# A two-layer diffusion backbone: host-side weight layout, sums of four steps, paired modulation pieces, and a re-dealt final norm

## The edit

Weights (`w_ada`, `w_in`, `w_out`, `w_ffn1/3/2`) are laid out on the host so that what one load brings to a partition is contiguous in memory. The sums of the attention are issued four steps at a time, or from two in a slot without V products. Modulation pieces go in pairs into one bank, with one copy and one turn for both, and `w_ada` loads are no longer tied to the attention's order on GpSimd. The context taps move from GpSimd to VectorE: latents and context lie in one buffer with a gap, and the second segment of layer 0 is 1295 wide. Three `AB` items come first in the mix stage. The last tile's FFN norm is scaled piecewise under the next tile's up product; layer 1's first root moves one tile ahead. The final norm's scaling is shared: ScalarE multiplies by the gain and GpSimd by the root for 8, 8, 4 and 3 chunks of the tiles, VectorE does the other 0, 0, 4 and 5; its sums on TensorE move behind up products, and the last tile is stored in four parts.

```diff
 LA = 2
-SLOT, S_COST, PV_COST, SUM_COST, TURN_COST = 10, 2, 2, 1, 2
 NE = 10
 SCALE_AT, NORM_AT, ROOT_AT, LAST_AT = (14, 11), (18, 15), (20, 17), (22, 26)
 CTX_LATER = 6
 TAPS_AT = ((4, 6, 7, 9, 10, 12, 13), (4, 5, 6, 8, 9, 14, 15, 16))
 TAPS_FIRST = (0, 1, 2, 3, 5, 8, 11)
-PTAP_EVERY = 4
+GAP = 15
 NARROW_L = 1
 
 
@@ -139,17 +138,20 @@
 
 NWA = 3
 MODS0 = 4
-MOD_AT = ((6, 11), (6,))
+MOD_TILES = (0, 2, 4, 5, 7, 8, 11, 13, 14, 16)
+MOD_AT = (6, 9)
 P2_AT = ((), (), (), (), (), (0, 1), (2, 3), (4, 5, 6, 7))
 NWP = INW // 256
 NEXT_AT = ((0, 1, 2), (3, 4, 5), (6, 7))
+LATE_AT = ((0, 1), (2, 3, 4), (5, 6, 7), ())
+END_DVE = (0, 0, 4, 5)
...
         if ends:
             sums(len(open_sums))
         elif open_sums:
-            fits = (SLOT - cost - TURN_COST) // SUM_COST
             held = open_sums[0][1] == 0 and tn and ki < 6 and open_sums[0][0] == tn
-            n = min(fits, len(open_sums), 4)
-            if n >= 2 and not held:
-                sums(n)
+            idle = out[-1][0] == "S"
+            if (len(open_sums) >= 4 or (idle and len(open_sums) >= 2)) and not held:
+                sums(min(4, len(open_sums)))
...
-        if l == 0 and ki - 3 in MOD_AT[tn % 2] and turns:
-            emit(("MODT", turns.pop(0)))
-        if l == 0 and ki in MOD_AT[tn % 2] and len(att_tiles(l)[tn][2]) > NCB and mods < 2 * NPIECE - MODS0:
+        if l == 0 and tn in MOD_TILES and ki == MOD_AT[1] + 3:
+            emit(("MODT", (MODS0 + mods) // 2 - 1))
+        if l == 0 and tn in MOD_TILES and ki in MOD_AT:
             emit(("MOD", MODS0 + mods))
-            turns.append(MODS0 + mods)
             mods += 1
         if (ki in TAPS_AT[l] or (l == 0 and tn == 0 and ki in TAPS_FIRST)) and taps < len(taps_dve(l)):
             out.append(("TAP", taps))
             taps += 1
-        if k % PTAP_EVERY == 1 and ptaps < len(taps_pool(l)):
-            out.append(("PTAP", ptaps))
-            ptaps += 1
...
-def conv_segs():
-    return [(0, 1024), (1024, 1024)]
+def conv_segs(l):
+
+    return [(0, 1024), (1024, 1024 + (GAP + NC if l < DEPTH - 1 else 0))]
...
+    early = (0, 2, 4)
+    out.extend(("AB", b) for b in early)
...
-            u = ps.open(("mod", i), bank)
+            first = i % 2 == 0
+            if first:
+                ps.open(("mod", i // 2), bank)
+            u = ps[("mod", i // 2)]
             w.wait_ge(a_silu_c.sem, a_silu_c.after(0))
             if i < MODS0:
                 w.wait_ge(ld_wa0[i].sem, ld_wa0[i].after(0))
@@ -586,16 +588,17 @@
             w.wait_ge(u.emptied, u.before)
             for k in range(KD):
                 for g in range(4):
-                    ins = e.matmul(u.ap[32 * g:32 * g + 32, 0:128], lhsT=sc_bf[:, k, :], rhs=wa_buf(i)[:, k, g * 128:(g + 1) * 128], start=(k == 0), stop=(k == KD - 1), tile_position=(0, 32 * g))
-            ins.then_inc(u.filled, 1)
-
-        def mod_turn(i, bank):
-
-            m = ps[("mod", i)]
-            u = ps.open(("modt", i), bank, emptiers=2)
+                    ins = e.matmul(u.ap[32 * g:32 * g + 32, 0:128], lhsT=sc_bf[:, k, 2:34] if first else sc_bf[:, k, 0:32], rhs=wa_buf(i)[:, k, g * 128:(g + 1) * 128], start=(first and k == 0), stop=(not first and k == KD - 1), tile_position=(0, 32 * g))
+            if not first:
+                ins.then_inc(u.filled, 1)
...
+            def last_sum(i):
+                u = ps.open(("fnorm", i), up_t[0] % 4)
+                up_t[0] += 1
+                if i < len(LAT) - 1:
+                    w.wait_ge(a_square.sem, a_square.after(n_norm(DEPTH, 0, 0) + i))
+                w.wait_ge(u.emptied, u.before)
+                for k in range(KD):
+                    if i == len(LAT) - 1:
+                        w.wait_ge(a_square_end.sem, a_square_end.after(k))
+                    ins = e.matmul(u.ap, lhsT=ones_bf, rhs=sqF[i % 2][:, k, :], start=(k == 0), stop=(k == KD - 1))
+                ins.then_inc(u.filled, 1)
...
+            def last_gain(i):
+
+                for k in range(END_DVE[i], KD):
+                    e.activation(out=XR[i][:, k, :], in_=XR[i][:, k, :], func=AF.Copy, scale=vT[:, DEPTH * VROWS + k:DEPTH * VROWS + k + 1]).then_inc(*a_gain.one())
 
             def last_squares(i):
                 t0, W = LAT[i]
                 for m in range(KD):
+                    if i == len(LAT) - 1 and m == 6:
+                        last_root(i - 1)
                     o = ps[("down", l, len(GROUPS) - 1, i, m)]
                     w.wait_ge(o.emptied, o.after)
                     ins = e.activation(out=sqF[i % 2][:, m, :], in_=XR[i][:, m, :], func=AF.Square)
-                ins.then_inc(*a_square.one())
...
+                            elif i == 2:
+                                norm_root(l + 1, 0, 0, rstdn, rstdn)
                             elif i == 3:
-                                if jj == 0:
-                                    norm_root(l + 1, 0, 0, rstdn, rstdn)
                                 for k in NEXT_AT[jj]:
                                     norm_shift1(l + 1, 0, 0, 0, tmp1, hTs[0], k)
+                        if (gi, i) == (0, 1):
+                            for k in LATE_AT[jj]:
+                                p2_shift(len(FT[l]) - 1, k)
                 if up == (0, 0):
                     norm_root(l, 1, FT[l][-1], log2, rstd2)
-                    for k in range(KD):
-                        p2_shift(len(FT[l]) - 1, k)
+                if last and up and up[0] == len(GROUPS) - 1 and up[1] >= 2:
+                    last_root(up[1] - 2)
+                    last_gain(up[1] - 2)
                 if last and down and down[0] == len(GROUPS) - 1:
                     last_squares(down[1])
-                    if down[1]:
-                        last_root(down[1] - 1)
+                    if down[1] == len(LAT) - 2:
+                        last_gain(down[1])
             if last:
                 last_root(len(LAT) - 1)
...
-                if up == (0, 0):
-                    tp = FT[l][-1]
-                    u = ps[("wout", l, tp, KD - 1)]
-                    w.wait_ge(u.emptied, u.after)
-                    norm_scale(l, 1, tp, XR[tp], rstd2, tmp2)
+                        if (gi, i) == (0, 1):
+                            tp = FT[l][-1]
+                            for k in LATE_AT[jj]:
+                                w.wait_ge(ps[("wout", l, tp, k)].emptied, ps[("wout", l, tp, k)].after)
+                                norm_scale1(l, 1, tp, XR[tp], rstd2, tmp2, k)
                 if down:
...
-            e.dma_start(out=wa_buf(i), in_=w_ada_d[l, :, pc * 512:(pc + 1) * 512].rearrange("(k p) n -> p k n", p=128)).then_inc(*landed.one())
+            e.dma_start(out=wa_buf(i), in_=w_ada_d[l, pc].rearrange("p (k n) -> p k n", k=KD)).then_inc(*landed.one())
...
-                for what, arg in att_order(l):
-                    if what == "MOD" and arg + NWA < 2 * NPIECE:
-                        load_wa(arg + NWA)
...
+                for i in range(MODS0 + NWA, 2 * NPIECE):
+                    load_wa(i)
+                u = ps[("mod", NPIECE - 1)]
                 w.wait_ge(u.filled, u.full)
             for k in range(KD):
-                e.dma_start(out=w_out[:, k, :], in_=w_out_d[l, k * 128:(k + 1) * 128, :]).then_inc(*ld_wout.one())
+                e.dma_start(out=w_out[:, k, :], in_=w_out_d[l, :, k * D:(k + 1) * D]).then_inc(*ld_wout.one())
 
 
...
-                e.dma_start(out=w1b[:, :, 0:cw], in_=w1_d[l, :, g0 * 128:g0 * 128 + cw].rearrange("(k p) n -> p k n", p=128)).then_inc(*ld_w1[gi % 2].one())
-                e.dma_start(out=w3b[:, :, 0:cw], in_=w3_d[l, :, g0 * 128:g0 * 128 + cw].rearrange("(k p) n -> p k n", p=128)).then_inc(*ld_w3[gi % 2].one())
-                e.dma_start(out=w2b[:, 0:gn, :], in_=w2_d[l, g0 * 128:g0 * 128 + cw, :].rearrange("(j p) n -> p j n", p=128)).then_inc(*ld_w2[gi % 2].one())
+                if gi:
+                    e.dma_start(out=w1b[:, :, 0:cw], in_=w1_d[l, :, KD * g0 * 128:KD * (g0 * 128 + cw)].rearrange("p (k n) -> p k n", k=KD)).then_inc(*ld_w1[gi % 2].one())
+                e.dma_start(out=w3b[:, :, 0:cw], in_=w3_d[l, :, KD * g0 * 128:KD * (g0 * 128 + cw)].rearrange("p (k n) -> p k n", k=KD)).then_inc(*ld_w3[gi % 2].one())
+                e.dma_start(out=w2b[:, 0:gn, :], in_=w2_d[l, :, g0 * D:(g0 + gn) * D].rearrange("p (j n) -> p j n", j=gn)).then_inc(*ld_w2[gi % 2].one())
+                if gi == 0:
+                    w.wait_ge(a_convsil.sem, a_convsil.after(n_conv(l, len(CONV[l]) - 1)))
+                    e.dma_start(out=w1b[:, :, 0:cw], in_=w1_d[l, :, KD * g0 * 128:KD * (g0 * 128 + cw)].rearrange("p (k n) -> p k n", k=KD)).then_inc(*ld_w1[gi % 2].one())
+
+
+        for i in range(len(LAT)):
+            w.wait_ge(a_rstd.sem, a_rstd.after(n_norm(DEPTH, 0, 0) + i))
+            for k in range(END_DVE[i], KD):
+                w.wait_ge(a_gain.sem, a_gain.after(n_pool(i, k)))
```

(82 more changed lines are left out.)

128 lines of the change are left out of this document (53 added, 75 removed).

## The computation

```
h = rms_norm(x, norm1_g) * (1 + sc1) + sh1      # sc, sh, g: silu(c) @ w_ada + b_ada, lat and ctx
q1,q2,k1,k2,v,uf,uc = split(h @ w_in)
o  = rms_norm((softmax(q1 k1') - lam*softmax(q2 k2')) v) * (1 - lam_init)  # latents see all keys
yf = real(fftn(uf, over tokens and 64 channels)) @ w_f
yc = silu(group_norm(depthwise_conv31(a * sigmoid(gate)) + b)) @ w_pw2     # a, gate = split(uc)
x  = x + g1 * (concat(o, yf, yc) @ w_out)
h2 = rms_norm(x, norm2_g) * (1 + sc2) + sh2
x  = x + g2 * ((silu(h2 @ w1) * (h2 @ w3)) @ w2)
# after both layers: rms_norm(x_latent, final_g)
```

## The kernel as it stood

| what | value |
|---|---|
| median of 3 runs | 2279.48 us |
| profiled execution, its time / span of its slowest core | 2279.38 / 2277.8 us |
| busy: PE / DVE / ACT / POOL | 2101.1 / 1299.2 / 1081.5 / 328.9 us |
| chain that ended last | PE 69%, ACT 15%, issue 7%, DVE 6%, DMA 2% |
| exponentials L1130 | x580, mean 1023 ns |
| taps L1452, 1024 wide | x240, mean 1329 ns |
| POOL tensor_tensor L1625, 512 wide | x64, mean 1272 ns |
| queue q0 (converting loads) | 77456 packets, 73.93 MB, 23.1% of 16 engines |
| queue q1 (plain loads) | 14960 packets, 83.10 MB, 11.3% of 16 engines |

### Profiler output for the unedited kernel

One profiled execution on the slowest core, in us unless ns is written; L12 is line 12 of the kernel. 1 busy time (PEld: TensorE's weight loads), 2 busy tenths in 40 slices (PEclk: granted clock), 3 DMA queues, 4 the chain that ended last, 5 costly groups with the idle time before them and its releaser, 6 DMA issues.

```text
span 2277.8 us, 41778 instructions; the slowest of 8 cores (2269.4 to 2277.8 us)
## 1 busy us (share of the span) xinstructions
PE 2101.1 (92%) x15154; PEld 972.4 (43%) x15154; DVE 1299.2 (57%) x1706; ACT 1081.5 (47%) x1405; POOL 328.9 (14%) x315
## 2 busy tenths in 40 slices
PE   1899888889799999999998999999989899999996
PEld 1345334333344545455444444333334344444442
DVE  1454788887555434444445555888855444434447
ACT  2454888889565111111113658999965511111124
POOL 2232465560200000000001230000010000000000
PEclk8999999999899999999999999999999999999998
DMA  9810856442552130330357202111155213302203
GB/s 176 155 40 17 136 99 105 87 75 55 166 145 33 24 56 1 56 43 1 42 93 177 76 1 52 52 45 44 44 154 153 31 26 56 52 5 42 42 1 148
DMA packets 92613, 159.71 MB, mean 70 GB/s; under 512 B 4544, under 2 KB 73728, under 8 KB 87936
## 3 DMA queue, kind: packets, MB, share of 16 engines
q0 software_dynamic: 77456, 73.93, 23.1%
q1 hardware_dynamic: 14960, 83.10, 11.3%
HBM read 214.00 MB, written 16.95 MB: 101 GB/s over the span
## 4 chain that ended last, share of the span: by engine, by line
PE 69%; ACT 15%; issue 7%; DVE 6%; DMA 2%; POOL 1%; ACTq 0%; DVEq 0%; another core or an unknown queue 0%; POOLq 0%
PE ps L950 27%; PE ps L966 14%; ACT arena L1130 11%; PE ps L643 5%; PE ps L927 5%; PE ps L712 3%; PE ps L674 3%; PE ps L692 3%; PE ps L655 2%; DMA arena<-w_ada 2%; PE ps L666 1%; PE ps L606 1%; PE ps L744 1%; DVE arena L1452 1%; ACT arena L1026 1%
## 5 line engine op out<-in xcount | busy, mean ns | idle before, releaser
L950 PE MATMUL ps<-arena 128*128 128x512 bf16 (+1 forms) x3168 | 659.6, 369 | 10.7 <-ACT arena L1249 10.7
L1130 ACT ACTIVATE arena<-ps 128x1024 bf16<-128x1024 f32 x580 | 555.0, 1023 | 43.5 <-PE ps L692 38.0
L1249 ACT ACTIVATE arena<-ps 128x512 f32<-128x512 f32 (+1 forms) x198 | 113.0, 573 | 787.9 <-PE ps L950 787.8
L950 PEld LDWEIGHTS ps<-arena 128*128 128x128 bf16 x3168 | 310.7, 98 | 350.8 <-issue 18.4
L1548 DVE TENSOR_TENSOR arena<-ps,arena 128x512 bf16<-128x512 f32 (+1 forms) x198 | 130.7, 662 | 499.6 <-PE ps L950 478.2
L712 PE MATMUL ps<-arena 64*128 64x512 bf16 x2296 | 341.8, 382 | 6.0 <-DVE arena L1458 5.8
L966 PE MATMUL ps<-arena 128*128 128x512 bf16 (+1 forms) x1584 | 337.0, 370 | 8.3 <-DVE arena L1568 8.3
L1568 DVE SCALAR_TENSOR_TENSOR arena<-ps,s_modT,arena 128x512 f32<-128x512 f32 (+1 forms) x432 | 298.2, 718 | 39.4 <-PE ps L966 15.1
L1452 DVE SCALAR_TENSOR_TENSOR arena<-arena,s_vT 128x1024 f32<-128x1024 bf16 x240 | 307.5, 1329 | 0.0
L692 PE MATMUL ps<-arena 64*128 64x256 bf16 x2320 | 228.2, 275 | 42.8 <-ACT arena L1130 38.4
L966 PEld LDWEIGHTS ps<-arena 128*128 128x128 bf16 x1584 | 155.0, 98 | 181.2 <-issue 15.8
(11 more groups left out here) (124 smaller groups left out, 1663.0 us busy)
## 6 DMA issues: line engine op xcount, KB each, us to landing
arena<-w_ada POOLq DMA_DIRECT2D x24, 1024.0 KB, 11.2
arena<-w_ffn POOLq DMA_DIRECT2D x24, 1024.0 KB, 18.9
arena<-rcp SPq DMA_DIRECT2D x34, 512.0 KB, 4.1
arena<-xT SPq DMA_DIRECT2D x8, 2048.0 KB, 14.6
arena<-xs SPq DMA_DIRECT2D x7, 2048.0 KB, 12.4
arena<-w_in POOLq DMA_DIRECT2D x18, 512.0 KB, 37.5
arena<-w_ffn POOLq DMA_DIRECT2D x12, 768.0 KB, 15.4
arena<-dft SPq DMA_DIRECT2D x6, 1453.5 KB, 14.5
```

Source lines behind the costliest of these rows:

```text
L950: ins = e.matmul(u.ap[:, 0:W], lhsT=wb[:, k, jj * 128:(jj + 1) * 128], rhs=h2T[:, k, t0:t0 + W], start=(k == 0), stop=(k == KD - 1))
L1130: e.activation(out=Ebufs[n_s % NE], in_=ps.pair(u.bank), func=AF.Exp, scale=0.125).then_inc(u.emptied, 1)
```

## On the chip

Run time stayed within half a per cent, down by 0.42%.

| | before | after |
|---|---|---|
| median time | 2282.82 us (7 runs) | 2269.20 us (7 runs) |
| ratio after / before, 95% interval | | 0.9958 [0.9944, 0.9973] |
| span of the slowest core in the profiled run | 2277.8 us | 2270.6 us |
| mean span of the eight cores in it | 2273.8 us | 2263.1 us |

The account below looks back on a forecast made before the run. TensorE was taken to bound most of the kernel, so only its waits could be won. End 12, start 5, FFN starts and layer boundary 8, first attention 5 and second 2 sum to 32 us off: 2247 us, range 2226 to 2265.

Parts of the forecast that it names:

- The weight loads: Start of the kernel, where TensorE waits 37 us for w_ada: longer contiguous runs should help, 5 us off.
- The end: From 2228 to 2278 us: VectorE's run of 24 scalings shrinks to 5 for the last tile, 12 us off.
- the wait of the last down products: End of the kernel: their wait for VectorE goes as well, counted within the 12 us off.
- The first attention: Layer 0's attention: fewer turns and copies and grouped sums give about 8 us; with wider taps against it, net 5 off.
- the wider taps: Layer 0's attention: VectorE gets some 22 us more work, so that the norms wait longer behind it.
- the danger that the prediction named: Layer 0's attention: wider taps make VectorE the limit and paired modulation pieces starve ScalarE, costing 35 us, ending at 2283 us.
- Grouped sums: Layer 0's attention: together with ten turns and copies fewer, they give about 8 us.
- The FFN's starts and the boundary of the layers: Both together 8 us off, since the last tile's scaling no longer stands ahead of the first gate activations.
- The second attention: Layer 1's attention, bound by ScalarE for 300 of 318 us, gains about 2 us.
- The forecast's likeliest case: Whole kernel: 32 us off, 2247 us; chance 0.74 of ending within 2%, 0.22 of being faster by over 2%.

## Afterwards

### Why the prediction was wrong

The kernel became 0.42% faster, ratio 0.9958 [0.9944, 0.9973], some 10 us of about 2279 where 32 had been forecast. The main cause of so small a gain is the new layout of the weights: it was counted as 5 us won and cost about 12, since it won 2.5 us at the start, cost the first projection 9.5 us and the first attention another 5. With the old layout put back and all else kept, the kernel took 2258.21 us, ratio 0.9895 [0.9852, 0.9938], 11 us less than with the new one. The second cause is the end of the kernel, where the re-dealt final norm won nothing of the 12 us counted for it. What the kernel did gain came from the context taps that left GpSimd (10.5 us when they were left out of the kernel before) and from the FFNs (10.6 us).

- **The weight loads: 5 us won was forecast; the start gained 2.5 us and the stage behind it lost 9.5.** The step that failed was to price the layout by the converting loads alone. The loads of x run beside them on the other queue. The second tile's took 13.0 us beside packets of 0.5 KB and 30.9 us beside packets of 4 KB, and TensorE then waited 14 us instead of 2 for what hangs on it. With `w_in` alone back in short runs it took 14.5 us and the projection 167.3 us instead of 175.4, so `w_in` is the neighbour that does it. The first tile's load, beside `w_ada`, went from 15.4 to 31.6 us. That took a part of the start's gain: the last `w_ada` piece landed 3.5 us earlier, at 40.7 us, but TensorE, which had waited 5.7 us for that x tile, took it up only at 42.1 us. The first attention lost its 5 us only in the changed kernel (333.5 us, and 328.3 with short runs); in the kernel before, the new layout alone left it at 340.6 us against 341.5. Which loads collide there was not isolated. The Trainium skill, page "DMA: Bandwidth & Descriptors", section "Queues, rings and completion order", says that a DMA engine takes turns between the queues and changes over only when a whole packet is done. By that rule longer packets on one queue take a larger share from the other, and the trace agrees in direction: the plain queue's share fell from 48% to 27%. It does not show the turns one by one: while the second x tile came before the change, 1921 packets of the converting queue passed beside 144 of the plain one.
- **The end: 12 us won was forecast, 0.4 us lost was measured (39.5 to 39.9 us).** Three steps failed. First, the count: the prediction set 24 scalings of VectorE in one run of 16 us against the last tile's share alone, 5 scalings and 3 products of GpSimd. The share of the tile before it comes in the same run, so 9 scalings and 7 products were left. Second, the cost: VectorE was taken at 0.66 us a scaling and GpSimd at 1.27 us, side by side. Beside each other, a scaling took 1.75 us instead of 0.74 and a product up to 1.77 us (1.29 in the median of all 23), and the 9 and 7 took 13.1 us together. With the last two tiles given to VectorE alone, 16 scalings took 10.7 us and the end 37.0 us. Third, the wait of the last down products, 3.0 us before, was to go; in its place TensorE waits 3.8 us for ScalarE, whose 8 gain copies (5.0 us) stand ahead of the squares. On core 3 the last scalings began 22 us after the last up product had started, and 18 us before the change; this ate what the shorter run of scalings had won. How much of it is that wait was not tried.
- **The first attention: 5 us won was forecast, 8.0 us measured, for other reasons than forecast.** The prediction charged the wider taps with 22 us more of VectorE. They did cost 290 ns each (1556 against 1267 ns), some 18 us for 62 of them, but VectorE got less busy, not more (258 us against 268 in 328 us of the stage on core 3). GpSimd's 122 operations no longer held it up, and the paired modulation pieces, with half as many copies and additions, took another 5 us off it (10.0 to 5.3 us). So the danger that the prediction named, VectorE as the limit of this stage at a cost of 35 us, did not come. In the kernel before, with GpSimd's context taps left out but for 2 of 62 and nothing put in their place, the stage fell from 341.5 to 331.0 us and the whole to 2269.16 us. Grouped sums, which the prediction counted as a gain, gave nothing: with the old sums the changed kernel took 2270.28 us and the stage 334.2 us. With short runs the stage took 328.3 us, 2.7 us less than with the taps merely left out, so some of the gain came from the rest of the change, pairs of modulation pieces among it; that was not isolated.
- **One mechanism stands behind the scalings of the end and the gain in the first attention: VectorE and GpSimd hold each other up.** The Trainium skill, page "SBUF — State Buffer", section "SBUF: two separate sides", says that VectorE and GpSimd share a pair of ports under an exclusive lock, and that an operation of VectorE with two SBUF inputs needs it against a GpSimd operation that reads SBUF. The traces agree in the attention (taps of 1024 elements 1398 ns beside GpSimd, 1268 without, and reciprocals, which read PSUM, 1747 ns in both) and at the end (1745 ns against 747).
- **The FFN's starts and the boundary of the layers: 8 us forecast, 10.6 us measured** (531.2 to 524.9 and 457.3 to 453.0 us), with 0.6 us more in the second projection. The mechanism was right: the wait of the first up products of layer 1 for ScalarE went from 6.1 to 0.3 us, and TensorE's waits in layer 0's FFN from 9.8 to 5.0 us.
- **The second attention: 2 us won was forecast, 0.9 us lost was measured** (286.4 to 287.3 us). The step that failed was to count a gain in a stage that was called bound by ScalarE, without saying where it would come from. ScalarE stayed busy for 297 of 319 us, and with the old sums the stage took 286.1 us, so grouping them cost about 1 us instead of winning any.

The forecast's likeliest case added five net gains, and both large errors have one kind of step in them: a resource that two streams share was priced for one of them.

### What to carry to other kernels

Before making DMA packets longer, look at what small or urgent load flies beside them on the other queue, and whether anyone waits for it. Here the quickest kernel measured had short runs throughout (2258.21 us); the long ones won 2.5 us at the start, nothing in the FFNs (524.9 and 453.0 us with either), and lost more elsewhere. Issuing the urgent load earlier, or long runs only where nothing urgent is in flight, was not tried. Work moved between VectorE and GpSimd should be priced by the two together, and by all the work that is left in the same stretch; what leaves GpSimd can pay even when VectorE gets more elements for it.

### What the runs showed of the hardware

- A 2 MB plain load of 14.6 KB packets landed in 13.0 us beside converting packets of 0.5 KB, and in 30.9 us beside packets of 4 KB. Over the same 31 us the converting queue moved about as much with either size (3.60 and 3.69 MB). In both windows the DMA engines were busy nearly all the time.
- Converting loads of four times the packet size (3.5 against 0.95 KB) took 18.8% instead of 23.1% of the DMA engines for the same 73.93 MB, a fifth less, far from in proportion to the number of packets.
- A VectorE scaling of 128x512 f32 took 747 ns alone and 1745 ns beside GpSimd products of the same size; 16 of them on VectorE alone (10.69 us) were quicker than 9 there and 7 on GpSimd (13.10 us). GpSimd's products took 1.29 us in the median of all 23 and up to 1.77 us beside VectorE.
- A tap of 1295 elements took 1556 ns against 1267 ns for 1024, so 290 ns for a wider operation replaced two operations of GpSimd (1455 and 964 ns) that had also held VectorE up.
